# Issuing the next unit's scores ahead of the turning in the two shortest query tiles of a sparse-attention stage

## What was changed

For units of tiles 1 and 0, the "sel" and "cmp" scores of the next unit are issued on TensorE before the present unit's first turning; VectorE reduces them before it computes the present unit's weights; ScalarE takes their exponentials right after its first evacuation. The "win" scores follow the first turning, and their exponentials come after the spread's evacuation, at the end of the unit. The order of the PSUM bank turns follows.

```diff
+SHORT = 1
@@ steps(u): which chunks of unit u+1 go where among the groups of unit u
         ch = chunks(u + 1)
+        if shape(u)[0] <= SHORT:
+            return n, {-1: ch[:2], 0: ch[2:]}, {0: ch[:2], n: ch[2:]}
         at = {}
@@ order of the bank turns
         n, at, _ = steps(u)
+        in_turn += [(u + 1, kind) for kind in at.get(-1, [])]
         for i in range(n):
@@ TensorE
             n, at, later = steps(u)
+            for kind in at.get(-1, []):
+                score(u + 1, kind)
             for i in range(n):
                 turn(u, i)
@@ VectorE
             n, at, later = steps(u)
+            for kind in at.get(-1, []):
+                reduced(u + 1, kind)
             weights(u)
```

## The computation

```python
# per block of queries, head h = (g, r):
s_c = q . ck * SCALE + bias          # compressed keys, one per 32 tokens
s_s = q . k_sel * SCALE + bias       # selected blocks (all 16 for the prompt)
s_w = q . k_win * SCALE + bias       # window of 512 tokens
o   = gate0 * softmax(s_c) @ cv + gate1 * softmax(s_s) @ v_sel + gate2 * softmax(s_w) @ v_win
```

## Baseline

| | before |
|---|---|
| median of 3 runs | 2039.51 us (2035.14 to 2040.23) |
| profiled execution, its own time | 2038.37 us |
| its span | 2036.7 us |
| TensorE busy | 1926.5 us (95%) |
| VectorE busy | 869.8 us (43%) |
| ScalarE busy | 584.9 us (29%) |
| mean granted TensorE clock | 0.974 |

### Its profile

How to read it: one execution, slowest core, us unless ns; L and a number is a source line. 1 busy time by engine, 2 the same in 40 slices (tenths; PEclk the granted TensorE clock), 3 DMA queues, 4 the chain that set the end, 5 groups by cost and what they waited for, 6 DMA issues and landing times.

```text
span 2036.7 us, 38049 instructions
## 1 busy us (share of the span) xinstructions
PE 1926.5 (95%) x15625; PEld 1749.4 (86%) x15625; DVE 869.8 (43%) x1701; ACT 584.9 (29%) x1203; POOL 151.1 (7%) x214
## 2 busy tenths in 40 slices
PE   6999999999785999869999999999999999999999
PEld 4778756666564898769999999999999999999998
DVE  6323156665212476632223334644244424442443
ACT  6224155666311143342212223212111211121121
POOL 2200000011220232300000000000000000000000
PEclk8999999999797999989999999999999999999999
DMA  7521662000256310232221032111111111111112
GB/s 240 81 70 49 252 161 74 2 2 2 59 162 229 106 34 25 65 87 78 78 70 47 22 104 73 50 44 39 54 45 48 39 54 42 51 39 54 42 51 86
DMA packets 164891, 148.18 MB, mean 73 GB/s; under 512 B 7769, under 2 KB 152138, under 8 KB 163698
## 3 DMA queue, kind: packets, MB, share of 16 engines
q1 hardware_dynamic: 156852, 126.39, 20.7%
q0 software_dynamic: 6208, 17.67, 3.5%
q10 hardware_dynamic: 1696, 2.22, 0.4%
HBM read 120.54 MB, written 29.99 MB: 74 GB/s over the span
## 4 chain that ended last, share of the span: by engine, by line
PE 55%; DMA 0%; DVE 0%; ACT 0%; issue 0%; SPq 0%; DVEq 0%
PE psum L246 18%; PE psum L247 18%; PE psum L248 18%; DMA state_rows<-in_state_conv 0%; PE psum L850 0%; DMA out_y_prompt<-ys 0%; PE psum L745 0%; PE psum L840 0%; PE psum L800 0%; DVE ys L725 0%; DVE hl L688 0%; DVE hid L684 0%; DVE t_wl L580 0%; ACT hh L518 0%; DVE conv_state L576 0%
## 5 line engine op out<-in xcount | busy, mean ns | idle before, releaser
L247 PE MATMUL psum<-xgl,t_wh 128*128 128x344 f32 x1056 | 338.2, 320 | 0.0
L246 PE MATMUL psum<-xgh,t_wh 128*128 128x344 f32 x1056 | 338.0, 320 | 0.0
L248 PE MATMUL psum<-xgh,t_wl 128*128 128x344 f32 x1056 | 337.3, 319 | 0.0
L247 PEld LDWEIGHTS psum<-xgl,t_wh 128*128 128x128 f32 x1056 | 198.6, 188 | 0.1
L248 PEld LDWEIGHTS psum<-xgh,t_wl 128*128 128x128 f32 x1056 | 198.4, 188 | 0.0
L246 PEld LDWEIGHTS psum<-xgh,t_wh 128*128 128x128 f32 x1056 | 198.2, 188 | 0.1
L246 PE MATMUL psum<-hh,t_wh 128*128 128x344 f32 (+2 forms) x456 | 146.3, 321 | 2.0 <-DVEq L686 1.7
L248 PE MATMUL psum<-hh,t_wl 128*128 128x344 f32 (+2 forms) x456 | 145.9, 320 | 0.0
L247 PE MATMUL psum<-hl,t_wh 128*128 128x344 f32 (+2 forms) x456 | 145.8, 320 | 0.0
L580 DVE TENSOR_TENSOR t_wl<-t_raw,t_wh 128x1024 fp32r<-128x1024 f32 (+1 forms) x93 | 113.0, 1215 | 33.7 <-ACT t_wh L499 28.6
L246 PE MATMUL psum<-xh,t_wh 128*128 128x344 f32 x384 | 123.9, 323 | 1.7 <-DVE t_wl L580 1.7
(11 more groups left out here) (445 smaller groups left out, 3893.2 us busy)
## 6 DMA issues: line engine op xcount, KB each, us to landing
t_raw<-in_w_gate SPq DMA_DIRECT2D x22, 512.0 KB, 3.8
t_raw<-in_w_up SPq DMA_DIRECT2D x22, 512.0 KB, 3.8
t_raw<-in_w_down SPq DMA_DIRECT2D x24, 384.0 KB, 3.3
cmp_pages<-in_cache_kv SPq DMA_DIRECT2D x64, 128.0 KB, 2.2
t_raw<-in_w_in SPq DMA_DIRECT2D x16, 512.0 KB, 4.2
raw_n<-in_w_in SPq DMA_DIRECT2D x24, 256.0 KB, 2.8
r_raw<-in_w_in SPq DMA_DIRECT2D x12, 512.0 KB, 3.9
xh_copy<-xh SPq DMA_DIRECT2D x1, 4128.0 KB, 18.6
```

The source lines that it names most:

```text
L246: pe.matmul(out, wh, xh, start=(first and k == 0), stop=False)
L247: pe.matmul(out, wh, xl, start=False, stop=False)
L248: mm = pe.matmul(out, wl, xh, start=False, stop=(last and k == n - 1))
```

## Forecast, written ahead of the run

Prediction: TensorE's idle gaps bound tile 1, a round trip bounds tile 0, where TensorE's work then sets the pace. Savings of 1.3 us and 5.2 us, 6.5 us in sum, from 2039.51 us give 2033 us, range 2028 to 2038 us.

## On the chip

New time over old: 0.994, so faster.

| | before | after |
|---|---|---|
| median of 5 runs | 2039.51 us (2035.14 to 2043.19) | 2026.01 us (2022.28 to 2028.37) |
| ratio, 95% interval | | 0.994 (0.9924 to 0.9956) |
| profiled execution, its own time | 2038.37 us | 2025.18 us |
| its span | 2036.7 us | 2023.5 us |

The account below looks back on a forecast made before the run.

Parts of the forecast that it names:

- Where the saving lands: Last eight of 32 attention units: page loads are over and a barrier follows, so savings, 6.5 us in sum, reach the end.
- Tile 0's new pace: Units 28 to 30: exponentials no longer wait for the spreading's evacuation; TensorE's work sets the pace, 4.3 us at full clock.
- The term: Tile 0, units 28 to 30 together: from 20.5 us to about 15.3 us, a saving of 5.2 us.
- The full-clock figure: Tile 0: estimated 4.3 us per unit at full clock, against some 6.2 us with gaps at the lower clock.
- The clock: Tile 0: whether the clock stays up decides between 4 and 9 us saved; 15.3 us for three units was called midway.
- Tile 1: Four units: scores put first fill only TensorE's idle gaps, 0.38 us per unit, about 1.3 us in all.
- The way it could have been slower: All seven units: scores put ahead delay turning, evacuation and exponentials by about 0.75 us, 2045 us; slower by over 0.3%: chance 0.05.

## Review

### Why the prediction was right in direction and half the size

**The main cause.** A unit is one head of one query tile. In the shortest tile (tile 0, units 28 to 31) each but the last was a round trip: TensorE turned (transposed) the probabilities and spread (broadcast) the reciprocal sums; ScalarE evacuated the turning, then stood idle until the spread was done, 1.96 us at full clock in unit 28 and 3.46 us at the lower level in unit 29, and only then took all six exponentials of the next unit; then TensorE turned again. With the selection and compressed scores issued first and their exponentials taken right after the turning's evacuation, this wait is gone. Units 28 to 30 fell from 20.50 to 10.38 us. With the order of before and TensorE's clock held up by filler matmuls, whose output nobody reads, they took 17.02 us, so 6.64 us of the 10.12 us are the order's own; the other 3.5 us are the clock, which no longer falls in the profiled execution. The order has two halves. At full clock, from one evacuation of the turning to the next, a unit took 5.67 us in the order of before; 4.56 us with the scores ahead but all exponentials behind the spread's evacuation, where ScalarE still waited 0.86 us; and 3.59 us with the whole change, where it did not wait for the spread. The change in this tile alone, without the other, shortened the stretch from the weights of unit 23 to the last combination by 9.73 us of the whole change's 12.52 us.

**Where the saving lands: right.** The forecast was that the units' saving would be saved at the end, because the page loads are over and a barrier follows. The next stage begins 6.5 us after the last combination before and after, and 12.5 us in the stretch stand beside 12.2 us by the ratio of the times.

**Tile 0's new pace: the step that failed.** The forecast had TensorE's own work set the pace afterwards, at an estimated 4.3 us per unit at full clock, or about 15.3 us for three units by the middle over both clock levels. Measured were 3.20, 3.87 and 3.31 us, 10.38 us together, and it is ScalarE that sets the pace: of the 3.59 us from one evacuation of the turning to the next it is busy for 3.06 us and waits 0.53 us for the turning. The estimate took two thirds of a unit as TensorE's work, a share read from the window of 530 to 545 us, which holds units 30 and 31 and 3 us behind the last combination. In unit 29 itself TensorE is shown busy for 6.45 of 7.42 us. And the middle of 4.3 and 6.2 us is 15.75 us for three units, not 15.3 us. The term was 5.2 us and measured 10.1 us. The full-clock figure would have given 7.6 us, so about half of what was missed lies in the pace and half in taking the middle on the clock.

**The clock: priced midway, and it stayed up.** The forecast said that the clock decides between 4 and 9 us and took the middle. With the change the granted clock is 1.00 in all these units. With the scores ahead but all exponentials left behind the spread, it was still 1.00 in units 28 and 29 and fell to 0.59 in unit 30. What in the denser order keeps it up is not shown.

**Tile 1: its bound was no bound.** Tile 1 is the next longer one, units 24 to 27. The forecast took TensorE's idle time, 0.38 us per unit, as the most that could be won, about 1.3 us for the four units (four times 0.38 us is 1.5 us). Up to unit 27 the change saved 2.40 us, and with the change in tile 1 alone 3.0 us. Unit 25 has the same 54 weight loads before and after, 3.62 and 3.64 us of them, but the matmuls are shown as busy for 5.06 us before and for 4.77 us after, the unit's whole length: a busy time that shrinks by the order alone was not all work. The weight loads give the safer bound, 3.62 us of 5.46 us before, with 1.84 us to win in this unit, of which 0.69 us were won. The Trainium skill, in "Perfetto Trace Analysis", section "Identifying the Most-Contended Engine", takes the same side: for TensorE, matmul busy time is a poor measure of headroom, and the FLOP utilization and the share of weight loads are to be taken instead. This trace agrees as to the weight loads: the unit shown busy for 5.06 us came down to 4.77 us, and they stayed below both.

**The way it could have been slower: not seen.** The forecast's counter-case was that scores put first would hold back the turning. With the whole change every unit from 24 to 30 is shorter, in tile 1 4.27 to 5.35 us instead of 4.81 to 6.04 us; only unit 23, which takes in the first of the scores put ahead, grew from 6.32 to 6.83 us. With all exponentials behind the spread's evacuation units of tile 1 grew to 5.89 us from 5.46 us, but there the exponentials came later than in the order of before, so that the scores' place is not shown to be the cause.

What was not tried is a run of the whole change with the clock held low, which would give the order's share from the other side, and one with the scores ahead in tile 1 and its exponentials left in their old place.

### What to carry to other kernels

Where engines hand work to each other in a ring, price a reordering by the round trip that it opens, engine by engine, and look for the engine that stands idle in it: here ScalarE's wait in front of the spread's evacuation, 1.96 us at full clock, was the place to put work. Moving the producer ahead was only half of it: at full clock it took a unit from 5.67 to 4.56 us, and letting the consumer's queue take the work early too brought it to 3.59 us. Then ask which engine sets the pace of the new ring; here it was ScalarE and not TensorE. For small matmuls take the weight loads, not the busy time of the matmuls, as the bound on what TensorE can give back.

### What the runs showed of the hardware

The granted clock fell in the order of before although TensorE never stood idle for more than 1.3 us in unit 28:

```profile
522.62 0.20 PEld L2167 LDWEIGHTS psum<-ident,s_sel 128*128 128x128 f32 x2 [1.29 <-issue]
```

Its weight loads covered 2.19 us of that unit's 5.67 us, and the next unit ran at 0.50, the lower level of 1.2 GHz. With twelve filler matmuls per unit, and with two in unit 28 and six in the units behind it, it stayed at 1.00 in the profiled executions. At the lower level the same 42 weight loads took 4.55 us, and 2.63 us in a unit at full clock (unit 29 with the scores ahead and all exponentials behind the spread's evacuation):

```profile
528.67:533.24 4.57, 3.63 (x42) 2.63 (x42) 2.42 (x16) 3.18 (x14) 0.90 (x2) 1.00 0.01 4
```

Filler has its own price: one 128 by 128 identity matmul in this type took about 0.23 us, and twelve per unit cost more than the clock gave back, 53.06 us against 51.92 us for the stretch, while two to six per unit won 3.49 us of it.
